# Rounding the input-projection blocks three steps ahead instead of four in a hybrid attention kernel

### What is the reference?

```python
def project(h, w_in, b_f):
    z = h @ w_in
    q, k, v, f, gate_b, gate_c, u = jnp.split(z, cuts, axis=-1)
    logf = jax.nn.log_sigmoid((f + b_f).astype(jnp.float32))
    return q, k, v, logf, gate_b, gate_c * u
...
    # trunk_layer
    h = rms_norm(x, g_pre_mix)
    q, k, v, logf, gate_b, cu = project(h, w_in, b_f)
    o_attn = attn_fn(q, k, v, logf).reshape(b, t, ATTN_DIM)   # softmax(q.k/8 + sums of logf) @ v, prompt and sample
    yc, conv_state = short_conv(cu, conv_prev, conv_w)
    o_conv = gate_b * yc
    merged = jnp.concatenate([rms_norm(o_attn, g_attn_out), rms_norm(o_conv, g_conv_out)], axis=-1)
    x = x + rms_norm(merged @ w_o, g_post_mix)
    h2 = rms_norm(x, g_pre_mlp)
    m = jnp.square(jax.nn.relu(h2 @ w_up)) @ w_down
    x = x + rms_norm(m, g_post_mlp)
```

### What was edited?

At step i ScalarE (`in_first`) and VectorE (`in_rest`) take input block i+3 instead of block i+4, and ahead of step 0 they take blocks 0 to 2 instead of 0 to 3. Buffers, semaphores and waits stay as they are: block 0 keeps its own buffer, and `in_first(i)` still waits for block i-3, which at step i-3 is the block of that very step.

```diff
--- before.py
+++ after.py
@@ -712,7 +712,6 @@
                         act.activation(by_piece(qz_hi[half * HD:(half + 1) * HD, head, :]), own_piece(b[head_half(head), :]), ACT.Copy, scale=HD ** -0.5).then_inc(sem("q_hi_done"), 1)
 
             in_first(2)
-            in_first(3)
             for i in range(IN_TILES):
                 if i == 13:
                     act.wait_ge(sem("s_turned"), 1)
@@ -746,8 +745,8 @@
                     act.wait_ge(sem("att_consts"), 48)
                     act.activation(mask_r[:, :], mask[:, :], ACT.Copy).then_inc(sem("mask_rounded"), 1)
                     act.activation(ident_r[:, :], ident[:, :], ACT.Copy).then_inc(sem("mask_rounded"), 1)
-                if i + IN_SLOTS + 1 < IN_TILES:
-                    in_first(i + IN_SLOTS + 1)
+                if i + IN_SLOTS < IN_TILES:
+                    in_first(i + IN_SLOTS)
 
                 if i == 11:
                     act.wait_ge(sem("s_nmax_done"), 1)
@@ -1057,8 +1056,7 @@
             in_rest(0)
             in_rest(1)
             sample_value_rows()
-            for i in range(2, IN_SLOTS + 1):
-                in_rest(i)
+            in_rest(2)
             for i in range(IN_TILES):
                 if i == 6:
                     forget_sums()
@@ -1078,8 +1076,8 @@
                     dve.tensor_scalar(l_one[:, :], l_exp[:, :], 1.0, None, ALU.add).then_inc(sem("l_one_done"), 1)
                 if i == 2:
                     forget_logs()
-                if i + IN_SLOTS + 1 < IN_TILES:
-                    in_rest(i + IN_SLOTS + 1)
+                if i + IN_SLOTS < IN_TILES:
+                    in_rest(i + IN_SLOTS)
 
                 if i == 10:
                     dve.wait_ge(sem("s_masked"), 1)
```

### What did one profiled run look like?

How to read it: one execution, slowest core, us unless ns; L and a number is a source line. 1 busy time by engine, 2 the same in 40 slices (tenths; PEclk the granted TensorE clock), 3 DMA queues, 4 the chain that set the end, 5 groups by cost and what they waited for, 6 DMA issues and landing times.

```text
span 607.3 us, 10170 instructions; the slowest of 8 cores (599.8 to 607.3 us)
## 1 busy us (share of the span) xinstructions
PE 577.8 (95%) x4064; PEld 553.3 (91%) x4064; DVE 309.2 (51%) x630; ACT 304.1 (50%) x536; POOL 44.0 (7%) x65
## 2 busy tenths in 40 slices
PE   7989999999999999979899897999999999999997
PEld 7989999999999988876687776999999999999996
DVE  3435252133123268532877786656976664443322
ACT  4643452243234386332766568644976653533411
POOL 0030000000000020100100000332000000000000
PEclk8989999999999999979999998999999999999999
DMA  8936438545543398443999605842676666465502
GB/s 253 323 107 181 141 113 226 165 147 164 179 127 96 100 286 239 130 100 125 236 213 205 195 18 194 267 150 70 195 231 182 186 180 207 139 205 185 168 1 71
DMA packets 43895, 101.72 MB, mean 167 GB/s; under 512 B 5700, under 2 KB 23268, under 8 KB 41544
## 3 DMA queue, kind: packets, MB, share of 16 engines
q1 hardware_dynamic: 42792, 99.61, 56.3%
q0 software_dynamic: 768, 1.18, 0.7%
q10 hardware_dynamic: 288, 0.27, 0.1%
HBM read 90.40 MB, written 10.65 MB: 166 GB/s over the span
## 4 chain that ended last, share of the span: by engine, by line
PE 77%; DVE 10%; ACT 5%; DMA 4%; issue 3%; SPq 0%; ACTq 0%; DVEq 0%
PE bank L1483 32%; PE bank L1253 31%; PE bank L1331 5%; DMA score_c<-ncum_scratch 2%; DVE p_hl L1118 2%; PE bank L1265 1%; DMA in_raw<-wt 1%; DMA par_c<-par 1%; PE bank L1436 1%; DVE score_b L1109 1%; DVE w_lo L1126 1%; PE bank L1377 1%; DVE score_a L1109 1%; PE bank L1425 1%; DVE hm_lo L1205 1%
## 5 line engine op out<-in xcount | busy, mean ns | idle before, releaser
L1126 DVE TENSOR_TENSOR w_lo<-raw,w_hi 128x1024 fp32r<-128x1024 f32 x68 | 83.2, 1236 | 49.9 <-ACT w_hi L777 49.4
L1253 PE MATMUL bank<-wkv_hi,xt_hi 128*128 128x384 f32 (+2 forms) x408 | 89.1, 327 | 4.3 <-DVE wkv_lo L914 2.8
L1253 PE MATMUL bank<-wkv_lo,xt_hi 128*128 128x384 f32 (+2 forms) x408 | 87.1, 322 | 0.0
L1253 PE MATMUL bank<-wkv_hi,xt_lo 128*128 128x384 f32 (+2 forms) x384 | 81.9, 322 | 0.0
L777 ACT ACTIVATE w_hi<-raw 128x1024 fp32r<-128x1024 f32 x68 | 71.0, 1056 | 18.1 <-PE bank L1483 16.1
L1253 PEld LDWEIGHTS bank<-wkv_hi,xt_hi 128*128 128x128 f32 x408 | 70.0, 191 | 4.8 <-DVE wkv_lo L914 3.0
L1253 PEld LDWEIGHTS bank<-wkv_lo,xt_hi 128*128 128x128 f32 x408 | 70.4, 191 | 0.0
L910 DVE TENSOR_TENSOR xt_lo<-xt_s,xt_hi 128x1024 fp32r<-128x1024 f32 x16 | 19.6, 1226 | 98.5 <-ACT xt_hi L609 98.4
L609 ACT ACTIVATE xt_hi<-xt_s 128x1024 fp32r<-128x1024 f32 (+1 forms) x17 | 17.6, 1038 | 98.1 <-PE bank L1253 85.9
L1253 PEld LDWEIGHTS bank<-wkv_hi,xt_lo 128*128 128x128 f32 x384 | 65.9, 190 | 0.0
L1483 PE MATMUL bank<-u_hi,w_hi 128*128 128x264 f32 x256 | 36.2, 284 | 0.5 <-DVE a_relu L1223 0.5
(11 more groups left out here) (272 smaller groups left out, 1009.8 us busy)
## 6 DMA issues: line engine op xcount, KB each, us to landing
raw<-wt SPq DMA_DIRECT2D x68, 512.0 KB, 4.8
xt_s<-xt SPq DMA_DIRECT2D x16, 512.0 KB, 5.3
xn_s<-xn SPq DMA_DIRECT2D x16, 512.0 KB, 3.6
in_raw<-wt SPq DMA_DIRECT2D x16, 512.0 KB, 10.1
wkv_raw<-wkv SPq DMA_DIRECT2D x8, 516.0 KB, 12.0
khi_scratch<-khi SPq DMA_DIRECT2D x16, 256.0 KB, 5.4
klo_scratch<-klo SPq DMA_DIRECT2D x16, 256.0 KB, 5.7
k_hl<-khi_scratch SPq DMA_DIRECT2D x8, 512.0 KB, 10.8
```

What stands on the lines that cost most here:

```text
L1126: dve.tensor_tensor(w_lo[e % W_SLOTS][:, :, :], raw_tile(e)[:, :, :], w_hi[e % W_SLOTS][:, :, :].bitcast(F32), ALU.subtract).then_inc(sem( ...
L1253: mm = pe.matmul(b[c][:, 0:W_CUTS[c + 1] - W_CUTS[c]], x[:, t % X_SLOTS if x is xt_lo else t % 2, k, :], w[:, k, W_CUTS[c]:W_CUTS[c + 1]], ...
```

### What were the times without the change?

| | before |
|---|---|
| time, median of 3 runs | 614.84 us (614.49 to 616.01) |
| time of the profiled execution | 609.13 us |
| its span, slowest core (core 1) | 607.3 us (cores: 599.8 to 607.3) |
| TensorE matmul busy | 577.8 us, 95% |
| VectorE busy | 309.2 us, 51% |
| ScalarE busy | 304.1 us, 50% |
| GpSimd busy | 44.0 us, 7% |
| the sixteen input blocks | about 212 to 285 us of the span |

### Faster or slower?

The kernel now needs 0.82% less time.

| | before | after |
|---|---|---|
| time, median of 10 runs each | 615.64 us | 610.64 us |
| ratio after to before | | 0.9918, interval 0.9893 to 0.9943 |
| time of the profiled execution | 609.13 us | 608.53 us |
| span of core 1 | 607.3 us | 603.7 us |
| mean granted clock of core 1 | 0.986 | 0.972 |

A forecast was written before the change was run, and what follows sets the result against it. The prediction took TensorE to set the pace in the sixteen input blocks, 3.14 us each. Savings of 3.2 us (wait), 2.5 (clock) and 0.5 (net early gain) sum to 6.2 us, giving 608.6 us, range 606.0 to 612.5.

The forecast's parts named there:

- main cause: Step 11, sample's exponentials: without ScalarE's wait for block 12, TensorE's 3.39 us wait shrinks, saving about 3.2 us; clock about 2.5.
- the early part: Input blocks up to the forget sums: 1.5 us lost around blocks 3 and 5, shorter forget-sums wait, net gain 0.5 us.
- The maxima: VectorE, sample step: maxima no longer behind block 14's rounding, ending near 264.2 against TensorE's arrival at 263.98.
- The early loss: Blocks 3 and 5: VectorE rounds block 3 behind a store wait, block 5's rest behind the forget logits' chain; 1.5 us lost.
- The early gain: Forget sums: one VectorE rounding fewer ahead, their 1.96 us wait mostly goes; net gain 0.5 us.
- What was inherited: Attention behind the input blocks: inherits the whole 6.2 us, since the same blocks release its loads.

The follow-up runs named there:

- the first comparison: The changed kernel against the kernel before, the comparison of the result table: 615.64 us before, 610.64 us after, ratio 0.9918.

### Why was the prediction right, and where it was not?

The forecast was 608.6 us, 6.2 us under 614.84. Measured were 610.64 us and a gain of 5.0 us (ratio 0.9918, 0.9893 to 0.9943); on another chip the gain was 6.7 us (0.9890, 0.9868 to 0.9912). The two intervals overlap, so the gains are not shown to differ. The main cause is that TensorE no longer stands 3.4 us for the sample's exponentials and no longer runs the next block at a granted clock of 0.56. The direction and this mechanism held; the early part was mis-sized, and in one profile the rest of the kernel did not keep the gain. That the time came out so near is in part luck: 6.2 us was the sum for core 1, whose input blocks became 6.1 us shorter, while those of the eight cores became 5.4 to 9.2 us shorter (7.1 in the mean) and the time 5.0.

**Main cause, right.** The forecast said that ScalarE's wait for block 12, ahead of rounding block 15, held back the sample's exponentials, and with them TensorE, for 3.39 us, and that the clock fell behind that gap. The wait was 3.4 us on every core. After the change TensorE waits 0.25 us, so that 3.1 us are won where 3.2 were expected. Between the turned exponentials and the product with the values, where block 13 lies, core 1 now takes 3.8 instead of 6.3 us: 2.5 us as expected, at a granted clock of 1.00 instead of 0.56. The other cores won 1.5 to 2.3 us there. With the exponentials alone moved ahead of block 15's rounding (and the maxima ahead of block 14's rest) in the old kernel, the input blocks became 5.0 of the 7.1 us shorter and the kernel took 0.9933 (0.9907 to 0.9959) of its time. With blocks 14 and 15 rounded ahead of the exponentials again in the changed kernel (and the rests of 13 and 14 ahead of the maxima), the 3.4 us wait returned on every core, with a clock of 0.55 behind it on the core that was read, and the kernel took 0.9950 (0.9923 to 0.9977) of the old one's time. So the cause is shown from both sides. That it is the larger part is shown by the input blocks, 5.0 against 1.7 us in the mean; in the time the two parts, 4.1 and 3.0 us, are not told apart.

**The maxima, right.** It said that VectorE's maxima come earlier too, as its rest of block 14 no longer precedes them. With the exponentials alone moved ahead in the old kernel and the maxima left in their place, the exponentials waited 0.59 us for the maxima and TensorE 1.15 us for the exponentials; with the maxima moved too TensorE waited 0.57. So ScalarE's place held 2.2 us of the wait and VectorE's place 0.6.

**The table load.** The exponentials follow block 14's rounding through a table load of 1.28 us. The Trainium skill, page "ScalarE: Activation LUTs", section "What ACT_TABLE_LOAD costs", gives 1283 ns for the load, and the trace agrees. The page adds a drain of about 1380 ns to each switch; here the rounding ends at 261.65, the load runs from 261.67, and the exponentials start at 262.96, so no such drain is to be seen, and the measurement decides.

**The early loss, size nearly right, cause half right.** It expected 1.5 us lost, at block 3, whose rest VectorE takes behind its wait for a store, and at block 5, whose rest falls behind the arithmetic of the forget logits. On core 1 the sums of the forget logits start 1.96 us later (234.84 instead of 232.88). But with block 3 rounded ahead of step 0 again in the changed kernel, the gap at block 3 vanished and blocks 4 and 5 waited in its place, and the stretch from block 0 to these sums took 22.4 to 24.8 us, against 21.9 to 23.3 in the changed kernel. So block 3's place does not set the loss. By the rows the chain of the forget logits does, from the store through both engines, with block 5's roundings at its end: ScalarE's too, which the forecast did not name. No run moved that chain, so this is read and not shown.

**The early gain, too small.** It expected a net gain of 0.5 us up to the turned forget sums, from core 1 alone, and core 1 won 0.3 (243.55 to 243.27). But five of the eight cores had waited 0.9 to 1.5 us for the logits too, after which their clock fell: core 0 had 1.5 and 1.7 us of waits and a granted clock of 0.74 from 235 to 248 us. On core 0 the stretch from block 0 to the turned forget sums fell from 35.8 to 31.3 us, in the mean over the cores from 33.3 to 31.2. In a further profile of each kernel the mean fell from 32.2 to 31.0, so this part is worth 1 to 2 us and varies between executions. The step that failed is reading one core's rows as those of all: the core that the page showed was among those with the least to win.

**What was inherited, half right.** It said that the attention behind inherits the whole sum. The attention does: 86.7 to 86.8 us on seven of eight cores, before and after. But in the first comparison's profile the four cores of one die were granted 0.81 in several windows of the up projection, which took 102.4 to 102.7 us there instead of 97.2, so that core 1, 6.0 us ahead at its first score, ended only 3.6 us ahead, though its attention had gained another 3.3 us that are not the change's. On the other chip the changed kernel held a mean clock of 0.990 or more on every core, and of the 7.2 us that its input blocks gave there 6.7 (5.4 to 8.0) arrived in the time. So the lower clock took part of the gain in that profile, and the changed kernel runs without it elsewhere. Whether the kernel before had it too in the first comparison is open.

### What carries over to other kernels?

An engine that works through its program in order charges each wait to everything behind it: a rounding that need not be ready for two blocks cost 3 us because the exponentials stood behind it, and the clock lost 1.5 to 2.5 us more on the next block. Ahead of a short chain on which the busiest engine depends, put only work whose inputs are already there; running further ahead than the consumer needs can be the slower order. And read a wait on every core before sizing it, since the cores of one program can differ by several microseconds at the same line.

### What was not expected of the hardware?

TensorE's granted clock can fall in a dense stage that has no wait in it: in the first comparison's profile all eight cores were granted 0.81 to 0.83 from 430 to 440 us and the four of one die 0.81 or 0.82 again from 460 to 470, 76 matmuls in 10 us on core 1 instead of 85, while on another chip the same program ran there at 1.00 throughout. The Trainium skill, page "TensorE: Matmul & The Clock Gate", section "Seeing it yourself", tells of a limiter that takes a whole die to 13/16 of the clock; the 0.81 agrees with that share, and so does the second of these windows, in which one die alone fell. A whole die is not what always falls: in the profile of the changed kernel with the old order of the late roundings put back, two cores of one die were granted 0.81 from 380 to 530 us and the other two 1.00, and where page and measurement differ the measurement decides. The executions at 1.00 with all eight cores in the same stage show that it is not always met.
